# Side work of a state-space scan: the order of VectorE's, ScalarE's and TensorE's instructions within a step is changed

## Chip, cores and metric

One core of a Trainium2 chip runs the whole program. The metric is the device time of one execution in microseconds; three executions are shown. Lower is better.

## What is computed

The reference is one inference step of a hybrid encoder layer: 1024 prompt tokens and 8 sequences of 16 sample tokens (T = 1152 rows in all, 9 chunks of 128). After a norm and one combined projection come a Mamba-2 state-space branch, a windowed attention branch, their gated merge, and a PEER expert layer. Only the state-space branch matters here:

```
decay = exp(where(causal, seg, -inf))            # seg from the cumulated decays
cb = einsum("blgn,bsgn->blsg", cc, bc)
y = einsum("blsgr,bsgrp->blgrp", cb[..., None] * decay, xc)
y = y + einsum("blgn,bgrpn->blgrp", cc, h) * exp(acum)[..., None]
h = exp(acum[:, -1])[..., None, None] * h + einsum("blgn,blgrp->bgrpn", bc, to_end[..., None] * xc)
...
y = y + d_skip * xs
y = y * silu(z)
y = y * rsqrt(mean(y * y, axis=-1) + EPS)        # per group of 256 columns
```

There are 32 heads in 8 groups of 4. The branch gives the normalized outputs, the last state of the prompt and the states of the 8 samples.

## The kernel before

The program is a row of phases, one after the other: front, projection, ssd_groups (the state-space stage), attention, branches, and the expert phase, which takes by far the longest. The change is inside ssd_groups.

That stage loops over the 8 groups of heads; a pair of groups is one turn of a loop, with the first and the last turn written out. Every engine has a function group(i, s, before, nxt), which walks over the 9 chunks c = 0 to 8 (LAST = 8, the samples) of group (i, s). Three things are interwoven in each step c:

- The scan itself, two chunks deep. prepare(c+1) on TensorE turns the chunk's x and B (lines 760 to 762) and cumulates the decays (767). VectorE's before_scan(c+1) adds the mask and scales x (1041, 1036); ScalarE's decays(c+1) takes the exponentials (875, 880, 883); GpSimd scales C (990); VectorE's masked(c+1) multiplies the decay matrix (1058) and so releases mt. Then scan(c) on TensorE (801 to 808) makes the outputs and the new state, and VectorE's after_scan(c) updates the running state hp (1084, 1085) and writes the outputs y (1068). prepare of the next group's chunk 0 needs vg_ready, which the copy of the group's decays sets (1026).
- The rest of the group before ("before"): four pairs of sample states, for each of which ScalarE makes masked rows (rows_of, 895), TensorE two products (states, 821) and VectorE an update (update_states, 1101 and 1105); squares of the gated output (900), their sum (add_squares, 1023), variances (830), roots (911), reciprocals (1000), spread (842) and normalize (1010). Their steps are given by small tables.
- Six gate products with 24 matmuls each (gates, 779) for a later phase, in the steps 0, 1, 3, 5, 6 and 7. ScalarE copies each out of its single PSUM bank psF (take_gates, 924) before the next may begin. VectorE makes the remainders of their weights (rest_of_gate_weights, 1019).

Each engine runs its instructions in the order in which they are written; what ties them together are semaphores. SyncE loads inputs: the gate inputs zT once var_r is there, the states h0 once the earlier ones are stored (hs_st), gate weights once the remainder is made (fw_lo). At the end of a group VectorE's gated (1112) multiplies y by z.

Of the kernel before, what the change touches and what calls it, by code (L numbers as in the profile page):

```python
# [11 lines left out]
P = 128  # L12
# [3 lines left out]
NB, TS = 8, 16  # L16
# [39 lines left out]
ALU = mybir.AluOpType  # L56
ACT = mybir.ActivationFunctionType
AX = mybir.AxisListType
ds = bass.ds
START = 1  # L60
# [563 lines left out]
def ssd_groups(nc, io, per, scr, vec, h):  # L624
# [8 lines left out]
    with ExitStack() as ctx:  # L633
# [55 lines left out]


        GATES = {0: 0, 1: 1, 3: 2, 5: 3, 6: 4, 7: 5}
        VAR_AT, SPREAD, USED = PAIRS, {5: (0, 2), 6: (2, NV)}, {6: (0, 1), 7: (2,)}

        def over_groups(eng, group):

# [51 lines left out]
        def _(pe):  # L747
# [64 lines left out]
            def states(i, s, p):  # L812

                g, n = i * 2 + s, (i * 2 + s) * PAIRS + p
                pe.wait_ge(bkb_r, n + 1 + START)
                if p < 2:
                    pe.wait_ge(used_r, g * NV + START)
                else:
                    pe.wait_ge(state_r, n - 1 + START)
                for e in range(2):  # L820
                    last = mm(psR[:, p % 2, e * W:(e + 1) * W], bkb[:, p % 2, e], xe_own[:], start=True, stop=True)
                last.then_inc(state_mm, 1)
# [22 lines left out]
            def group(i, s, before, nxt):  # L845
                for c in range(NT):
                    following = after_step(i, s, c, nxt)
                    if following:
                        prepare(*following)
                    if before and c < PAIRS:  # L850
                        states(*before, c)
                    if before and c == VAR_AT:
                        variances(*before)
                    if c in GATES:
                        gates(i, s, GATES[c])
                    if before and c in SPREAD:
                        spread(*before, *SPREAD[c])
                    scan(i, s, c)

            prepare(0, 0, 0)  # L860
# [7 lines left out]
        def _(act):  # L868
# [69 lines left out]
            def group(i, s, before, nxt):  # L938
                for c in range(NT):
                    following = after_step(i, s, c, nxt)  # L940
                    if following:
                        decays(*following)
                    if before:
                        if c < PAIRS - 1:
                            rows_of(*before, c + 1, before is OPENING)
                        if c == 0:
                            squares(*before)
                        if c == VAR_AT:
                            roots(*before)
                            store_states(*before)  # L950
                        if c == 7:
                            store_y(*before)
                    if c == 1:
                        round_gate_weights(i, s, 1, before is None)
                    if c == 6 and nxt:
                        round_gate_weights(*nxt, 0)
                    if c in GATES:
                        take_gates(i, s, GATES[c])
                    if c == LAST:
                        rows_of(i, s, 0, before is None)  # L960
                        store_last_state(i, s)

            round_gate_weights(0, 0, 0, True)
            decays(0, 0, 0)
            over_groups(act, group)
            rows_of(*FINAL, 1)
            squares(*FINAL)
            for p in range(2, PAIRS):
                rows_of(*FINAL, p)
# [23 lines left out]
        def _(dve):  # L993
# [28 lines left out]
                dve.wait_ge(sq_r, i * 2 + s + 1 + START)  # L1022
                v.tensor_tensor(sq[:, 0], sq[:, 0], sq[:, 1], ALU.add).then_inc(sum_r, 1)

            def decays_of(i, s):
                v.tensor_copy(vg[:, s].rearrange("p k t r -> p (k t r)"), vec[:, ds(i * 2 + s, 1)].rearrange("p g k t r -> p (g k t r)")).then_inc(vg_ready[s], 1)

            def scalars_of(ch, i, s):
                g = i * 2 + s
                ch.step(v.tensor_copy(sg[:, s, 0], skip[:, ds(g, 1)].rearrange("p g j -> p (g j)")))  # L1030
                ch.link(v.tensor_copy(sg[:, s, 1], gain[:, ds(g, 1)].rearrange("p g j -> p (g j)")))

            def before_scan(i, s, c):

                q, u, ms, at = chunk(i, s, c)
                scaled = lambda out, kind: v.tensor_tensor(
                    out.rearrange("p (r d) -> p r d", d=HD), psT[:, q, 0:W].rearrange("p (r d) -> p r d", d=HD),
                    vg[:, s, kind, c].unsqueeze(2).to_broadcast([P, R, HD]), ALU.mult)
                dve.wait_ge(cum[q], u + 1 + START)
                dve.wait_ge(y_r[q], u + START)  # L1040
                v.tensor_tensor(seg[:, q], psA[:].rearrange("p (r l) -> p r l", r=R),
                                neg[ms].unsqueeze(1).to_broadcast([P, R, P]), ALU.add).then_inc(seg_r[q], 1)
                dve.wait_ge(tr[q], u + 1 + START)
                dve.wait_ge(s_r[q], u + START)
                if c == 0:
                    dve.wait_ge(vg_ready[s], i + 1 + START)
                if c == LAST:
                    dve.wait_ge(state_mm, (i * 2 + s) * PAIRS + START)
                scaled(xdt[:, q], 2)
                scaled(xe_own[:] if c == LAST else xe[:, q], 3).then_inc(xdt_r[q], 1)  # L1050
# [9 lines left out]
            def after_scan(ch, i, s, c):  # L1060

                q, u, ms, at = chunk(i, s, c)
                g = i * 2 + s
                dve.wait_ge(y_r[q], u + 1 + START)

                def outputs():
                    for j in range(2):
                        ins = v.scalar_tensor_tensor(out=y[:, s, j, at], in0=xT[:, s, j, at], scalar=sg[:, s, 0, j:j + 1],
                                                     in1=psY[:, q, j * P:(j + 1) * P], op0=ALU.mult, op1=ALU.add)
                    ins.then_inc(y_read[q], 1)  # L1070

                if c == 0:
                    dve.wait_ge(x_in[s], i * 64 + 64 + START)
                    dve.wait_ge(y_st[s], i * 16 + START)
                    dve.wait_ge(s_r[q], u + 1 + START)
                    outputs()
                    dve.wait_ge(hp_st, g * 16 + START)
                    v.tensor_copy(hp[:], psY[:, q, 256:512]).then_inc(h_done[q], 1)
                elif c < LAST:
                    hv = hp[:].rearrange("p (r d) -> p r d", d=HD)  # L1080
                    pq, n = previous(i, s, c)
                    dve.wait_ge(h_done[pq], n + START)
                    dve.wait_ge(s_r[q], u + 1 + START)
                    ch.link(v.tensor_tensor(hv, hv, ea[:, q, :, P - 1:P].to_broadcast([P, R, HD]), ALU.mult))
                    v.tensor_tensor(hp[:], hp[:], psY[:, q, 256:512], ALU.add).then_inc(h_done[q], 1)
                    outputs()
                else:
                    outputs()
                    dve.wait_ge(ea_r[q], u + 1 + START)
                    v.tensor_copy(ea_own[:].unsqueeze(3), ea[:, q].rearrange("p r (b t) -> p b r t", t=TS)[:, :, :, TS - 1:TS]).then_inc(h_done[q], 1)  # L1090

            def update_states(i, s, p):

# [20 lines left out]
            def group(i, s, before, nxt):  # L1114
                ch = Steps(dve, chain, PER, i, before=2 + s * PER // 2)
                for c in range(NT):
                    following = after_step(i, s, c, nxt)
                    if following:
                        before_scan(*following)
                    if before:  # L1120
                        if c < PAIRS:
                            update_states(*before, c)
                        if c == 1:
                            add_squares(*before)
                        if c == VAR_AT + 1:
                            reciprocals(*before)
                        for n in USED.get(c, ()):
                            normalize(*before, n)
                    if c == 3:
                        rest_of_gate_weights(i, s, 1)  # L1130
                    if nxt:
                        if c == 4:
                            decays_of(*nxt)
                        if c == 7:
                            rest_of_gate_weights(*nxt, 0)
                        if c == LAST:
                            scalars_of(ch, *nxt)
                    if following:
                        masked(*following)
                    after_scan(ch, i, s, c)  # L1140
                    if c == LAST:
                        gated(i, s)

            dve.wait_ge(small, 32 + START)
            decays_of(0, 0)
            scalars_of(Steps(dve, chain), 0, 0)
            rest_of_gate_weights(0, 0, 0)
            before_scan(0, 0, 0)
# [1581 lines left out]
```

## Time and profile before

| what | value |
|---|---|
| median of 3 executions | 4882.42 us |
| lowest and highest | 4878.4 and 4890.81 us |
| the profiled execution | 4882.42 us |
| its span | 4880.6 us |
| granted TensorE clock over the span | 0.956 |
| TensorE busy | 4496.4 us (92%) |
| VectorE busy | 3562.2 us (73%) |
| ScalarE busy | 1821.0 us (37%) |
| GpSimd busy | 1509.6 us (31%) |

The profiled execution is one of the three, and the span is the time between its first and its last instruction. Busy shares are means over phases with different limits; the stage of the change takes about a tenth of the span. The granted clock is given as a share of TensorE's full rate of 2.4 GHz; 0.50 is its lower level, 1.2 GHz.

### The profile page before, as it was taken

Reading aid. Unit: us, or ns where it says so; the run is one execution under the profiler, and the core shown is the slowest. Engines: PE = TensorE matmul, PEld = TensorE weight load, DVE = VectorE, ACT = ScalarE, POOL = GpSimd, SP = SyncE. Lnnn points to the kernel's source line nnn. Section 1 sums busy time; section 2 is a strip of 40 time slices with the busy share of each in tenths; the row PEclk is TensorE's granted clock in tenths of the full one; section 3 lists DMA queues with packets and bytes.
Section 4 is the critical chain, followed back from the end, with each engine's and each line's share of the span. In section 5 each row is a group of like instructions: output and inputs, shape, how many; then the busy total and the mean of one; then the engine's idle time right before and its main releaser. Section 6 shows DMA issues by size and latency. Waiting matters only on the chain. (4 is left out here: it accounts for less than half of the span.)

```text
span 4880.6 us, 82865 instructions
## 1 busy us (share of the span) xinstructions
PE 4496.4 (92%) x28631; PEld 4181.8 (86%) x28631; DVE 3562.2 (73%) x6760; ACT 1821.0 (37%) x3801; POOL 1509.6 (31%) x1358
## 2 busy tenths in 40 slices
PE   7999999799989899969885769999999999999996
PEld 5999999799975589968875669999999999999995
DVE  3101555476756523447999979999999999999998
ACT  3111333244435531234444963333333333333332
POOL 0000000011110000000000017777777777777773
PEclk9999999899987799989997999999999999999998
DMA  4232222344433244337995569999999999999996
GB/s 164 107 137 100 82 91 87 124 140 142 144 109 68 53 168 166 140 125 290 353 342 199 196 235 363 360 376 374 368 377 372 376 370 375 371 377 377 376 369 246
DMA packets 350785, 1170.20 MB, mean 240 GB/s; under 512 B 40128, under 2 KB 91456, under 8 KB 344256
## 3 DMA queue, kind: packets, MB, share of 16 engines
q0 software_dynamic: 147456, 536.94, 29.3%
q1 hardware_dynamic: 160480, 483.07, 27.6%
q10 hardware_dynamic: 42720, 148.52, 8.1%
q8 instruction: 74, 1.21, 0.1%
q14 instruction: 55, 0.45, 0.0%
HBM read 971.20 MB, written 197.46 MB: 239 GB/s over the span
## 5 line engine op out<-in xcount | busy, mean ns | idle before, releaser
L2284 POOL DMA_INDIRECT ex_vr<-in_expert_v,ex_at x512 | 631.0, 1232 | 234.9 <-issue 154.4
L2471 DVE SCALAR_TENSOR_TENSOR ex_acc_rows<-ex_vr,ex_wt,ex_acc_rows 128x1024 f32<-128x1024 f32 x512 | 649.1, 1277 | 1.8 <-DMA ex_vr<-in_expert_v,ex_at 0.6
L2282 POOL DMA_INDIRECT ex_ur<-scr_u_rows,ex_at x512 | 562.8, 1099 | 282.3 <-issue 118.1
L2463 DVE SCALAR_TENSOR_TENSOR ex_ur<-ex_ur,h_rows 128x1024 f32<-128x1024 f32 x512 | 616.2, 1217 | 26.6 <-DMA ex_ur<-scr_u_rows,ex_at 25.9
L2276 POOL COPY ex_at<-picked_at 128x4 uint32 x128 | 101.9, 796 | 1473.0 <-POOLq L125 1472.5
L990 POOL TENSOR_TENSOR sd_cts<-sd_cT,sd_ea 128x512 f32<-128x512 f32 x72 | 98.6, 1370 | 1262.4 <-ACT sd_ea L880 1262.4
L2294 PE MATMUL ex_ps<-hd_hi,ex_u_hi 128*128 128x320 f32 x2048 | 469.6, 311 | 20.9 <-PEq L125 16.5
L2294 PE MATMUL ex_ps<-hd_lo,ex_u_hi 128*128 128x320 f32 x2048 | 469.4, 311 | 0.0
L2294 PE MATMUL ex_ps<-hd_hi,ex_u_lo 128*128 128x320 f32 x2048 | 468.3, 310 | 0.0
L2385 ACT ACTIVATE ex_gel<-ex_dot 128x1 f32<-128x1 f32 x512 | 103.6, 202 | 894.1 <-DVE ex_ur L2463 894.1
L479 DVE TENSOR_TENSOR pr_w_lo<-pr_w,pr_w_hi 128x1024 fp32r<-128x1024 f32 x56 | 68.6, 1226 | 489.4 <-ACT pr_w_hi L475 489.4
L2294 PEld LDWEIGHTS ex_ps<-hd_hi,ex_u_hi 128*128 128x128 f32 x2048 | 343.5, 189 | 21.6 <-issue 17.8
L2314 PE MATMUL ex_pv<-ex_g_hi,ex_v_hi 128*128 128x320 f32 x1024 | 329.0, 321 | 19.3 <-DVE ex_acc L2457 18.8
L2294 PEld LDWEIGHTS ex_ps<-hd_lo,ex_u_hi 128*128 128x128 f32 x2048 | 344.9, 189 | 0.0
L2294 PEld LDWEIGHTS ex_ps<-hd_hi,ex_u_lo 128*128 128x128 f32 x2048 | 344.2, 189 | 0.0
L331 PE MATMUL pr_ps<-h_hi,pr_w_hi 128*128 128x384 f32 x1392 | 320.6, 338 | 13.2 <-DVE h_lo L304 10.0
L331 PE MATMUL pr_ps<-h_lo,pr_w_hi 128*128 128x384 f32 x1392 | 317.6, 335 | 0.0
L331 PE MATMUL pr_ps<-h_hi,pr_w_lo 128*128 128x384 f32 x1392 | 317.4, 335 | 0.0
L2314 PE MATMUL ex_pv<-ex_g_lo,ex_v_hi 128*128 128x320 f32 x1024 | 317.0, 310 | 0.0
L2314 PE MATMUL ex_pv<-ex_g_hi,ex_v_lo 128*128 128x320 f32 x1024 | 315.5, 308 | 0.0
L331 PEld LDWEIGHTS pr_ps<-h_hi,pr_w_hi 128*128 128x128 f32 x1392 | 248.2, 189 | 18.9 <-issue 14.9
L2457 DVE TENSOR_TENSOR ex_acc<-ex_acc,ex_pv 128x320 f32<-128x320 f32 x512 | 244.5, 478 | 8.1 <-PE ex_pv L2314 7.4
(361 smaller groups left out, 11174.1 us busy)
## 6 DMA issues: line engine op xcount, KB each, us to landing
pk_raw_u<-in_expert_u SPq DMA_DIRECT2D x128, 512.0 KB, 6.6
scr_u_rows<-pk_rows_u ACTq DMA_DIRECT2D x128, 512.0 KB, 6.2
ex_u<-in_expert_u SPq DMA_DIRECT2D x128, 512.0 KB, 6.7
ex_v<-in_expert_v SPq DMA_DIRECT2D x128, 512.0 KB, 8.4
scr_gate<-gt_stage SPq DMA_DIRECT2D x10, 4096.0 KB, 12.6
ex_gate<-scr_gate SPq DMA_DIRECT2D x32, 1280.0 KB, 8.9
pr_w<-in_w_main SPq DMA_DIRECT2D x58, 512.0 KB, 4.6
scr_xbc<-pr_out ACTq DMA_DIRECT2D x32, 576.0 KB, 3.8
```

The costliest lines, as they stand in the source:

```text
L331: last = nc.tensor.matmul(ps[:, c, 0:CW], w[a][:, k], x[b][:, k, c * CW:(c + 1) * CW], start=(k == 0 and (a, b) == SPLIT[0]), stop=(k == k ...
L479: nc.vector.tensor_tensor(w2[1][:, s], w[:, s], w2[0][:, s].bitcast(F32), ALU.subtract).then_inc(w_lo[s], 1)
L990: nc.gpsimd.tensor_tensor(cts[:, q], cT[:, s, at].unsqueeze(1).to_broadcast([P, R, P]), ea[:, q], ALU.mult).then_inc(cts_r[q], 1)
L2276: nc.gpsimd.tensor_copy(at_now[:, h], at[:, :, ds(b * 2 + h, 1)].rearrange("p s j -> p (s j)")).then_inc(now_r, 1)
L2282: nc.gpsimd.indirect_dma_start(out=ur[:, s], out_offset=None, in_=scr["u_rows"], in_offset=by).then_inc(ur_in[s], 16)
L2284: nc.gpsimd.indirect_dma_start(out=vr[:, s], out_offset=None, in_=io["expert_v"].rearrange("j i d -> (j i) d"), in_offset=by).then_inc(vr_ ...
L2294: last = nc.tensor.matmul(ps[:, c, 0:HW], u2[x][:, e, k], hd[y][:, k, c * HW:(c + 1) * HW], start=(k == 0 and (x, y) == SPLIT[0]), stop=(k ...
L2314: last = nc.tensor.matmul(pv[:, 0:HW], v2[x][:, e, d * P:(d + 1) * P], g2[y][:, r, e, c * HW:(c + 1) * HW], start=(e == 0 and (x, y) == SP ...
L2385: nc.scalar.activation(gel[:, m:m + 1], dot[:, m:m + 1], ACT.Gelu_apprx_tanh).then_inc(gel_r, 1)
L2457: v.tensor_tensor(acc[:, j // 2, a:a + HW], acc[:, j // 2, a:a + HW], pv[:, 0:HW], ALU.add).then_inc(sum_r, 1)
L2463: v.scalar_tensor_tensor(out=ur[:, s], in0=ur[:, s], scalar=1.0, in1=rows[:, s], op0=ALU.mult, op1=ALU.mult, accum_out=dot[:, m:m + 1]).th ...
L2471: v.scalar_tensor_tensor(out=acc_g[:, s], in0=vr[:, s], scalar=wt[:, m:m + 1], in1=acc_g[:, s], op0=ALU.mult, op1=ALU.add).then_inc(row_r[ ...
```

## The change

The same instructions are issued in another order. On VectorE, after_scan(c) and masked(c+1) come ahead of the group's side work of that step, and not behind it; inside after_scan the outputs come ahead of the state. The sample states' products and updates are in the steps 1, 2 (two pairs) and 3 rather than 0, 1, 2 and 3; the first pair's rows are made in step 0 rather than in the last step of the group before; the reciprocals, spread and normalizing come a step or half a step earlier; the decays of the next group are copied in step 7 rather than in step 4.

```diff
-        VAR_AT, SPREAD, USED = PAIRS, {5: (0, 2), 6: (2, NV)}, {6: (0, 1), 7: (2,)}
+        STATES = {1: (0,), 2: (1, 2), 3: (3,)}
+        MASKS = {0: (0, 1), 1: (2,), 2: (3,)}
+        VAR_AT, SPREAD, USED = 4, {5: (0, 2), 6: (2, NV)}, {5: (0, 1), 6: (2,)}
...
 # TensorE, group()
-                    if before and c < PAIRS:
-                        states(*before, c)
-                    if before and c == VAR_AT:
-                        variances(*before)
+                    if before:
+                        for p in STATES.get(c, ()):
+                            states(*before, p)
+                        if c == VAR_AT:
+                            variances(*before)
+                        if c in SPREAD:
+                            spread(*before, *SPREAD[c])
                     if c in GATES:
                         gates(i, s, GATES[c])
-                    if before and c in SPREAD:
-                        spread(*before, *SPREAD[c])
                     scan(i, s, c)
...
 # ScalarE, group()
-                        if c < PAIRS - 1:
-                            rows_of(*before, c + 1, before is OPENING)
+                        for p in MASKS.get(c, ()):
+                            rows_of(*before, p, before is OPENING)
...
                     if c == LAST:
-                        rows_of(i, s, 0, before is None)
                         store_last_state(i, s)
...
 # VectorE
-            def decays_of(i, s):
-                v.tensor_copy(vg[:, s]..., vec[:, ds(i * 2 + s, 1)]...).then_inc(vg_ready[s], 1)
-
             def scalars_of(ch, i, s):
                 g = i * 2 + s
+                v.tensor_copy(vg[:, s]..., vec[:, ds(g, 1)]...).then_inc(vg_ready[s], 1)
                 ch.step(v.tensor_copy(sg[:, s, 0], ...))
                 ch.link(v.tensor_copy(sg[:, s, 1], ...))
+                dve.wait_ge(vg_ready[s], i + 1 + START)
...
 # VectorE, after_scan()
                 dve.wait_ge(y_r[q], u + 1 + START)
+                if c < LAST:
+                    dve.wait_ge(s_r[q], u + 1 + START)
                 if c == 0:
                     dve.wait_ge(x_in[s], i * 64 + 64 + START)
                     dve.wait_ge(y_st[s], i * 16 + START)
-                    dve.wait_ge(s_r[q], u + 1 + START)
-                    outputs()
+                (the two outputs of line 1068, then_inc(y_read[q], 1), for every c)
+                (then, as before: the copy of ea for LAST, the copy of hp for c == 0, else state times decay and plus the new state)
...
 # VectorE, group()
                     if following:
                         before_scan(*following)
+                    after_scan(ch, i, s, c)
+                    if following:
+                        masked(*following)
                     if before:
-                        if c < PAIRS:
-                            update_states(*before, c)
                         if c == 1:
                             add_squares(*before)
-                        if c == VAR_AT + 1:
+                        for p in STATES.get(c, ()):
+                            update_states(*before, p)
+                        if c == VAR_AT:
                             reciprocals(*before)
                         for n in USED.get(c, ()):
                             normalize(*before, n)
                     if c == 3:
                         rest_of_gate_weights(i, s, 1)
-                    if nxt:
-                        if c == 4:
-                            decays_of(*nxt)
-                        if c == 7:
-                            rest_of_gate_weights(*nxt, 0)
-                        if c == LAST:
-                            scalars_of(ch, *nxt)
-                    if following:
-                        masked(*following)
-                    after_scan(ch, i, s, c)
+                    if c == 7 and nxt:
+                        rest_of_gate_weights(*nxt, 0)
+                        scalars_of(ch, *nxt)
                     if c == LAST:
                         gated(i, s)
```

## Rows read from the trace of the kernel before

**Rows 1.** Page of the profile, busy time, share and instructions of each engine.
```profile
PE 4496.4 (92%) x28631; PEld 4181.8 (86%) x28631; DVE 3562.2 (73%) x6760; ACT 1821.0 (37%) x3801; POOL 1509.6 (31%) x1358
```

**Rows 2.** Windows: one group, then the stage; length, busy per engine, granted clock, DMA.
```profile
1053.00:1116.00 63.00, 62.96 (x515) 58.42 (x514) 43.95 (x91) 27.48 (x70) 11.69 (x9) 0.97 0.40 138
919.50:1441.00 521.50, 508.99 (x4134) 469.21 (x4134) 355.48 (x729) 232.89 (x591) 98.63 (x72) 0.98 0.38 132
```

**Rows 3.** Waits by engine, 1000 to 1368 us: total us, times, longest.
```profile
PE sd_psT L760 <- issue: 3.1, 1, 3.1
...
DVE sd_h L1084 <- PE sd_psY L808: 45.3, 30, 2.5
```

**Rows 4.** Timeline of TensorE in that group: start us, us, line, tiles, count.
```profile
1056.41 0.53 PE L779 MATMUL sd_psF<-h_hi,sd_gate_w_hi 128*128 128x384 f32 x1
...
1062.47 0.38 PE L760 MATMUL sd_psT<-const,sd_xT 128*128 128x128 f32 x2
...
1063.91 1.03 PE L821 MATMUL sd_psR<-sd_xe_own,sd_bkb 128*128 128x256 f32 x4
1064.87 0.45 PE L803 MATMUL sd_psY<-sd_cts,sd_h 128*64 128x128 f32 x4
...
1076.41 2.07 PE L830 MATMUL sd_psR<-const,sd_zT 128*128 128x1 f32 x18
...
1105.66 0.38 PE L760 MATMUL sd_psT<-const,sd_xT 128*128 128x128 f32 x2
```

**Rows 5.** Timeline of VectorE in that group.
```profile
1058.52 2.22 DVE L1023 TENSOR_TENSOR sd_zT<-sd_zT 128x1152 f32<-128x1152 f32 x1
...
1062.77 0.42 DVE L1084 TENSOR_TENSOR sd_h<-sd_h,sd_ea 128x256 f32<-128x256 f32 x1 [1.43 <-PE sd_psY L808]
...
1064.11 0.69 DVE L1041 TENSOR_TENSOR sd_seg<-sd_psA,const 128x512 f32<-128x512 f32 x1
...
1065.38 0.68 DVE L1101 TENSOR_TENSOR sd_h<-sd_h,sd_ea_own 128x512 f32<-128x512 f32 x1
1066.10 0.69 DVE L1105 TENSOR_TENSOR sd_h<-sd_h,sd_psR 128x512 f32<-128x512 f32 x1
1067.53 0.69 DVE L1058 TENSOR_TENSOR sd_seg<-sd_seg,sd_psT 128x512 f32<-128x512 f32 x1 [0.74 <-ACT sd_seg L883]
...
1072.02 2.09 DVE L1019 TENSOR_TENSOR sd_gate_w_lo<-sd_gate_w,sd_gate_w_hi 128x1024 fp32r<-128x1024 f32 x1
...
1077.88 0.22 DVE L1026 COPY sd_vec<-decay_vec 128x144 f32 x1
...
1093.72 2.71 DVE L1010 SCALAR_TENSOR_TENSOR sd_y<-sd_y,sd_skip_gain,sd_psR 128x512 f32<-128x512 f32 x4
...
1102.06 1.23 DVE L1019 TENSOR_TENSOR sd_gate_w_lo<-sd_gate_w,sd_gate_w_hi 128x1024 fp32r<-128x1024 f32 x1 [0.21 <-DVE sd_y L1010]
```

**Rows 6.** Timeline of ScalarE in that group.
```profile
1053.27 0.68 ACT L895 ACTIVATE sd_bkb<-sd_bk_own,const 128x128 f32<-128x128 f32 x2
1053.85 2.11 ACT L900 ACTIVATE sd_zT<-sd_y 128x2304 f32<-128x2304 f32 x1
1055.87 0.46 ACT L924 COPY sd_gate_out<-sd_psF 128x384 f32<-128x384 f32 x1
...
1080.01 1.28 ACT L911 ACT_TABLE_LOAD   x1
1081.30 0.27 ACT L911 ACTIVATE sd_rs<-sd_psR,eps 128x9 f32<-128x9 f32 x1
```

**Rows 7.** Windows around and behind two waits, and behind the variances.
```profile
926.80:930.30 3.50, 3.48 (x15) 3.50 (x16) 2.04 (x4) 1.03 (x4) 1.27 (x1) 0.57 1.02 415
1080.00:1083.50 3.50, 3.50 (x17) 3.45 (x16) 2.40 (x6) 1.55 (x2) 0.19 (x1) 0.52 0.89 271
1175.50:1182.50 7.00, 5.43 (x21) 5.10 (x22) 4.37 (x6) 0.85 (x3) 0.01 (x1) 0.51 0.53 171
```
**Rows 8.** Timeline of TensorE, the first group's second chunk; in brackets its wait.
```profile
926.82 2.05 PE L767 MATMUL sd_psA<-const,sd_vec 128*128 128x128 f32 x8 [3.23 <-ACT sd_ea L880]
```

More of the change, by code:

```diff
@@ L965, in _ @@
             over_groups(act, group)
-            rows_of(*FINAL, 1)
+            for p in range(2):
+                rows_of(*FINAL, p)
             squares(*FINAL)
@@ L1023, in add_squares @@
                 v.tensor_tensor(sq[:, 0], sq[:, 0], sq[:, 1], ALU.add).then_inc(sum_r, 1)
-            def decays_of(i, s):
-                v.tensor_copy(vg[:, s].rearrange("p k t r -> p (k t r)"), vec[:, ds(i * 2 + s, 1)].rearrange("p g k t r -> p (g k t r)")).then_inc(vg_ready[s], 1)
             def scalars_of(ch, i, s):
                 g = i * 2 + s
+                v.tensor_copy(vg[:, s].rearrange("p k t r -> p (k t r)"), vec[:, ds(g, 1)].rearrange("p g k t r -> p (g k t r)")).then_inc(vg_ready[s], 1)
                 ch.step(v.tensor_copy(sg[:, s, 0], skip[:, ds(g, 1)].rearrange("p g j -> p (g j)")))
                 ch.link(v.tensor_copy(sg[:, s, 1], gain[:, ds(g, 1)].rearrange("p g j -> p (g j)")))
+                dve.wait_ge(vg_ready[s], i + 1 + START)
             def before_scan(i, s, c):
@@ L1044, in before_scan @@
                 dve.wait_ge(s_r[q], u + START)
-                if c == 0:
-                    dve.wait_ge(vg_ready[s], i + 1 + START)
                 if c == LAST:
@@ L1064, in after_scan @@
                 dve.wait_ge(y_r[q], u + 1 + START)
[L1066 to L1070, printed above, removed]
+                if c < LAST:
+                    dve.wait_ge(s_r[q], u + 1 + START)
                 if c == 0:
@@ L1074, in after_scan @@
                     dve.wait_ge(y_st[s], i * 16 + START)
-                    dve.wait_ge(s_r[q], u + 1 + START)
-                    outputs()
+                for j in range(2):
+                    ins = v.scalar_tensor_tensor(out=y[:, s, j, at], in0=xT[:, s, j, at], scalar=sg[:, s, 0, j:j + 1],
+                                                 in1=psY[:, q, j * P:(j + 1) * P], op0=ALU.mult, op1=ALU.add)
+                ins.then_inc(y_read[q], 1)
+                if c == LAST:
+                    dve.wait_ge(ea_r[q], u + 1 + START)
+                    v.tensor_copy(ea_own[:].unsqueeze(3), ea[:, q].rearrange("p r (b t) -> p b r t", t=TS)[:, :, :, TS - 1:TS]).then_inc(h_done[q], 1)
+                    return
+                if c == 0:
                     dve.wait_ge(hp_st, g * 16 + START)
                     v.tensor_copy(hp[:], psY[:, q, 256:512]).then_inc(h_done[q], 1)
-                elif c < LAST:
+                else:
                     hv = hp[:].rearrange("p (r d) -> p r d", d=HD)
@@ L1082, in after_scan @@
                     dve.wait_ge(h_done[pq], n + START)
-                    dve.wait_ge(s_r[q], u + 1 + START)
                     ch.link(v.tensor_tensor(hv, hv, ea[:, q, :, P - 1:P].to_broadcast([P, R, HD]), ALU.mult))
                     v.tensor_tensor(hp[:], hp[:], psY[:, q, 256:512], ALU.add).then_inc(h_done[q], 1)
[L1086 to L1090, printed above, removed]
             def update_states(i, s, p):
@@ L1144, in _ @@
             dve.wait_ge(small, 32 + START)
-            decays_of(0, 0)
             scalars_of(Steps(dve, chain), 0, 0)
```

## The prediction

> **What bounds the stage now.** I read the page's busy shares first: TensorE is the busiest engine of the program [rows 1]. The change touches one function, the state-space stage (ssd_groups, about 919 to 1441 us of the trace, granted clock 0.98), so I cut one group of heads out of it by windows: 63.00 us long, TensorE busy 62.96, VectorE 43.95, ScalarE 27.48 [rows 2]. Ends of matmuls are modelled, so "busy" alone proves little; the waits settle it. Over 368 us of steady state TensorE waited once, 3.1 us, for nothing that the profile names, and for no other engine [rows 3]. VectorE in the same stretch sat 45.3 us before line 1084, for the matmul that ends a scan. So TensorE's own stream is the limit, and each wait put into it is added to the end. VectorE's 19 us of idle time per group are the currency: they cost nothing as long as its results are early.
>
> The next question is how early. The timeline of TensorE between two scans without a gate product in between shows it [rows 4]: prepare starts at 1062.47, the pair of state products at 1063.91 (so prepare takes 1.44) and the next scan at 1064.87 (the pair takes about 0.9). VectorE's timeline beside it [rows 5]: it begins line 1084 at 1062.77, 0.30 after TensorE has left the scan, and the three steps of after_scan (state times decay, plus the new state, outputs) take until 1064.11, 1.34 in whatever order. The mask product of the next chunk (line 1058) takes 0.69, 0.60 until the next instruction can follow. A state update is 0.72 + 0.69, the sum of squares 2.2, the remainder of gate weights 1.23 when undisturbed, a pair of normalizing operations of 512 columns half of 2.71, the copy of the decays 0.22.
>
> **What the change does, part by part.** No arithmetic instruction is added or removed; all cost is order. Call E(c) the time at which TensorE leaves scan(c) and goes on. In the kernel before, VectorE does its side work (state updates, squares, gate remainder, normalizing) before masked and after_scan of the step, while the scan is still running. Afterwards it first waits for the scan in after_scan, then does masked, and only then the side work. So all side work starts at E(c) + 0.30 + 1.34 + 0.60 = E(c) + 2.24. TensorE asks for its results in the next step, right behind prepare, at E(c) + 1.44. Six places in a group meet this:
>
> (A) Step 7 to 8. Line 1026 (decays of the next group) moves from step 4 to the end of step 7, behind the gate remainder. prepare(next, 0) waits for it with all that is queued on TensorE. Ready at 2.24 + 1.23 + 0.22 = 3.7; TensorE is there at 0: wait 3.7 per group that has a successor. Now this copy stands 28 us ahead of its use (1077.88 against 1105.66) [rows 4, 5]. If the gate remainder runs at the 2.09 that the one at 1072.02 took, the wait is 4.6.
>
> (B) Step 1. TensorE's gate product 1 waits until ScalarE has copied product 0 out. ScalarE's chain in step 0 is masks, squares 2.11, copy 0.46, ending at 1056.33; the product began at 1056.41 [rows 4, 6], so this is already just in time. The change adds a second pair of masks (0.58 from one start to the next group) in front of it, and masked now stands ahead of the long gated, which makes before_scan(1) and with it ScalarE 0.6 later; and TensorE comes 0.9 earlier, since states(0) has moved out of step 0. Wait 0.58 + 0.6 + 0.9 = 2.1.
>
> (C) Step 2. states(2) is now directly behind states(1) and waits for update 0, which VectorE does behind add_squares at step 1: 2.24 + 2.2 + 0.72 + 0.69 = 5.8. TensorE is there after prepare and states(1), 1.44 + 0.9 = 2.3: wait 3.5.
>
> (D) Step 3. states(3) waits for update 1: 2.24 + 1.41 = 3.65 against 1.44: wait 2.2.
>
> (F) Step 4. variances waits for update 3: the same sum, 2.2.
>
> (G) Step 5. spread has moved ahead of the gate product and waits for the reciprocals. From E(3): VectorE finishes update 3 at 3.65 and the gate remainder at 4.9, starts before_scan(5), and the decays are done 3.42 later (1064.11 to 1067.53), 8.3; table load 1.28 and root 0.27 with what lies between, 9.9; reciprocal 10.1. TensorE: variances from 3.65 for 2.0, scan(4) 1.6, prepare 1.44: 8.7. Wait 1.4.
>
> (H) Step 6. spread(2) waits for the first normalizing pair: 2.24 + 1.35 = 3.6 against 1.44: wait 2.15.
>
> Sum per group 3.7 + 2.1 + 3.5 + 2.2 + 2.2 + 1.4 + 2.15 = 17.2. B to H occur in the seven groups with a predecessor, A in the seven with a successor: 7 x 17.2 = 121. In group 0 nothing of a predecessor is pending; there only steps 2 and 4, which have no gate product, meet mt: 0.30 + 1.34 + 0.69 - 1.44 = 0.9 each, 1.8. Together 122 us.
>
> Costed at nothing: the DMA queue of SyncE. Its gate inputs wait for variances and its state input for the states' store, both some 5 to 10 us later in the group, and the gate weights' loads behind the gate remainder of step 3 move likewise, but they are used only from the last step on; in the group shown variances start at 1076.41 and the last scan follows after 1105.66, about 29 us later [rows 4]. If that cover were gone the last scan would wait. The final tail keeps its order. GpSimd waits for exponentials alone. The outputs now wait for line 808 too, which after_scan needed anyway within the same 0.30.
>
> **The clock.** Waits have a second price. Behind the wait of 3.23 us that ended at 926.82 the next 3.5 us had a granted 0.57; the 7.0 us from 1175.5, around and behind the one wait of 3.1 us [rows 3], had 0.51, so the 1.2 GHz level; and in the group of rows 2 the variances (eighteen one-column instructions in 2.07) were followed by 3.5 us at 0.52 although nothing waited [rows 4, 7, 8]. Half rate for 3.5 us costs about 1.7 us of dense stream. I count such a drop for the three places that have a gap of over 3 us or the variances behind a wait (A, C, F), and none for the waits of about 2: 7 x 3 x 1.7 = 36, less the 2 that the variances cost now. That makes 34. Bounds: nothing, if the drops fall into stretches in which TensorE waits anyway; 7 x 6 x 1.7 = 71 if every wait but G brings one; and twice that for A, by the 7 us case, another 12. The nearest rows are the two waits of 3 us, so I take 34.
>
> The Trainium skill ("TensorE: Matmul & The Clock Gate", HAM oscillation) describes a stream broken by a wait in each tile, which starts at half rate each time anew. By that rule all six waits would count, and the sum would be 122 + 71 rather than 122 + 34. The trace agrees for waits of 3 us [rows 7, 8] and shows none of 2 us in this stage.
>
> Total: 122 + 34 = 156 us. The profiled execution took 4882.42 (span 4880.6 and 1.8 around it), which is also the median of the three: 4882.4 + 156 = 5038 us.
>
> **Rivals.**
> 1. Waits as computed, clock hardly touched. For it: in the low stretches TensorE would partly wait anyway, and G and D absorb a slow prepare. 4882 + 122 = 5004, 4985 to 5015.
> 2. Every wait brings a drop, some of them long. For it: six gaps in 80 us, no undisturbed stretch over 15 us. 122 + 71 + 12: 5087, to 5110.
> 3. The waits absorb each other: a late scan lets VectorE catch up, and only A and C, where extra work lies in the chain, are real: 7 x 7.2 = 50, plus 24 for the clock: 4957. Against it: VectorE's side work hangs on the same E(c) that starts TensorE's step, so it cannot get ahead.
> 4. Not slower. One mechanism: TensorE's 63 us per group hold hidden gaps (ends are modelled), and the new waits only fill them. It decides if these gaps are as long as the waits, 2 us behind each prepare. Price 0, time 4882; with the earlier spread a few us could even be gained. Against it: 1062.47, 1063.91, 1064.87 follow each other with no room [rows 4].
>
> **How the numbers follow.** Forecast (5015 to 5075) 0.50; rival 1 0.20; rival 2 0.14; rival 3 0.12; rival 4 0.04, of which half within the bound and half a gain. The time is that of the forecast, 5038. The range takes rival 1 whole, half of rival 3 and most of rival 2: 4960 to 5095. 0.3% of this kernel is 15 us; that is about what a measurement can tell from no change. Faster 0.02, same 0.02, slower 0.96.
>
> **What would show it.** In the profile after: the stage longer by 150 us and every other stage unchanged. TensorE's waits by name: line 760 for sd_vec line 1026, about 26 in all (7 times 3.7); line 821 for sd_h line 1105, 7 x 5.7 = 40; line 830 for line 1105, 15; line 842 for the reciprocal and for line 1010, 25; line 779 for ScalarE's copy out, 15. A group takes 80 us of waits and work at full clock, 85 with the drops. VectorE's wait for the scan grows by what its side work no longer covers. Granted clock of the stage falls from 0.98 to about 0.9. Wrong would be: no named wait at one of the six places (its term falls), a group of under 75 us (rival 3), or a clock as high as now (rival 1).

## The result

The changed kernel takes 5049.2 us (median of four, 5035.6 to 5052.1), the kernel before 4880.4 in the same comparison: ratio 1.0326, 95% interval 1.0303 to 1.035. The medians are 169 us apart; the ratio rests on 21 executions of the changed kernel (5018 to 5055 us) and gives 3.3%, about 159 us. The forecast was 156 us, range 4960 to 5095. The profiled execution took 5048.9 with a span of 5047.1.

The page of the profile after says where to look first: TensorE is as busy as the clock lets it be, but its share has fallen.

```profile
PE 4563.4 (90%) x28631; PEld 4229.5 (84%) x28631; DVE 3546.2 (70%) x6760; ACT 1821.4 (36%) x3801; POOL 1509.0 (30%) x1358
```

TensorE executes as many matmuls as before [rows 1]. To measure the stage I take the time from its first matmul to the first of the attention stage, since both are plain in any trace: 920.0 to 1469.4 before, 549.4 us, and 920.4 to 1633.3 after. These are the windows (length, busy time per engine, granted clock, DMA): first the stage in the kernel before, then what lies ahead of the stage and the stage itself in the kernel after:

```profile
920.00:1469.40 549.40, 516.80 (x4169) 476.56 (x4169) 358.96 (x736) 234.57 (x594) 98.63 (x72) 0.96 0.38 133
```
```profile
0.00:919.50 919.50, 863.45 (x5060) 818.28 (x5060) 317.75 (x539) 247.72 (x288) 4.85 (x6) 0.97 0.31 111
920.40:1633.30 712.90, 587.09 (x4169) 529.94 (x4169) 344.24 (x736) 234.94 (x594) 92.36 (x72) 0.87 0.29 102
```

The stage has grown by 163.5 of the 166.5 us of span. The stages ahead of it are unchanged (clock 0.97 in both, TensorE busy 862.65 us before and 863.45 after), and from the attention stage to the end it is 3413.8 us against 3411.2. TensorE's busy time in the stage has grown by 70 us with the same work, and the granted clock has fallen from 0.96 to 0.87: that is about the price of the clock (the ends of matmuls are modelled, so it is not exact), and the rest, 163.5 - 70 = 93, is idle time. The idle time has names. These are TensorE's waits from 930 to 1600 us in the kernel after, which leaves out the stage's first and last steps (total us, times, longest); before there was one in 368 us [rows 3]:

```profile
PE sd_psR L823 <- DVE sd_h L1101: 31.1, 14, 2.5
PE sd_psR L832 <- DVE sd_h L1101: 14.8, 7, 2.2
PE sd_psR L844 <- DVE sd_y L1013: 14.5, 7, 2.1
PE sd_psT L762 <- DVE sd_vec L1030: 14.1, 4, 3.6
PE sd_psT L762 <- issue: 13.3, 4, 3.5
PE sd_psF L781 <- ACT sd_gate_out L927: 3.4, 4, 1.4
PE sd_psR L844 <- DVE sd_rs L1003: 3.1, 6, 0.7
...
PE sd_psY L805 <- DVE sd_seg L1058: 1.4, 2, 0.7
```

Line 823 is C and D, 832 is F, 844 is H and G, 781 is B and 805 the two waits of group 0. Of the eight at line 762 (for four the profile names no releaser) seven are A, about 24 us, and one of some 3 stood in the kernel before too [rows 3]. With two small ones they make 99 us, 96 of them new. The 93 us of idle time agree with that. The timeline of TensorE in two steps of one group shows C and then D; the numbers in brackets are the waits:

```profile
1184.86 1.03 PE L823 MATMUL sd_psR<-sd_xe_own,sd_bkb 128*128 128x256 f32 x4
1188.43 1.10 PE L823 MATMUL sd_psR<-sd_xe_own,sd_bkb 128*128 128x256 f32 x4 [2.53 <-DVE sd_h L1101]
...
1195.79 1.10 PE L823 MATMUL sd_psR<-sd_xe_own,sd_bkb 128*128 128x256 f32 x4 [1.52 <-DVE sd_h L1101]
```

The first pair of state products runs at once, the second stands until VectorE has made its update. VectorE's side of A, in its timeline: it sits idle for 3.16 us until the scan of step 7 has ended, and only then come outputs, state, mask product, gate remainder and the copy that TensorE needs:

```profile
1153.50 0.60 DVE L1071 SCALAR_TENSOR_TENSOR sd_y<-sd_xT,sd_skip_gain,sd_psY 128x128 f32<-128x128 f32 x2 [3.16 <-PE sd_psY L810]
1154.02 0.42 DVE L1085 TENSOR_TENSOR sd_h<-sd_h,sd_ea 128x256 f32<-128x256 f32 x1
1154.47 0.42 DVE L1086 TENSOR_TENSOR sd_h<-sd_h,sd_psY 128x256 f32<-128x256 f32 x1
1154.81 0.68 DVE L1058 TENSOR_TENSOR sd_seg<-sd_seg,sd_psT 128x512 f32<-128x512 f32 x1
1155.41 1.22 DVE L1022 TENSOR_TENSOR sd_gate_w_lo<-sd_gate_w,sd_gate_w_hi 128x1024 fp32r<-128x1024 f32 x1
1156.55 0.23 DVE L1030 COPY sd_vec<-decay_vec 128x144 f32 x1
```

What follows on TensorE is the other half of the loss: prepare, which takes 1.44 at full clock [rows 4], and the last scan with its 16-column matmuls run at the lower level. Its timeline and the window around it:

```profile
1156.83 0.69 PE L762 MATMUL sd_psT<-const,sd_xT 128*128 128x128 f32 x2 [3.44 <-DVE sd_vec L1030]
...
1157.95 1.92 PE L769 MATMUL sd_psA<-const,sd_vec 128*128 128x128 f32 x8
1159.79 1.92 PE L803 MATMUL sd_psY<-sd_cts,sd_h 128*64 128x16 f32 x18
...
1166.68 0.69 PE L762 MATMUL sd_psT<-const,sd_xT 128*128 128x128 f32 x2
```
```profile
1156.80:1170.50 13.70, 13.67 (x104) 13.12 (x105) 5.19 (x11) 1.92 (x6) 1.28 (x1) 0.54 0.15 49
```

From prepare to the end of the last scan it is 9.9 us. TensorE is busy for all of the 13.7 us of this window at a granted 0.54. By windows of half a microsecond such a stretch of 13.5 to 14 us stands behind four of the seven A's in this kernel; behind the other three it is 3 to 3.5 us, once two of them.

### The profile page after: what moved, and what is told of

It is laid out like the page before. It is cut to its first block and busy times, and to the rows that moved or that the text cites. A ratio compares the mean times of both kernels' runs of the same rounds, so it can differ in the third digit from the quotient of the medians.

```text
span 5047.1 us, 82861 instructions
## 1 busy us (share of the span) xinstructions
PE 4563.4 (90%) x28631; PEld 4229.5 (84%) x28631; DVE 3546.2 (70%) x6760; ACT 1821.4 (36%) x3801; POOL 1509.0 (30%) x1358
## 5 line engine op out<-in xcount | busy, mean ns | idle before, releaser
L1071 DVE SCALAR_TENSOR_TENSOR sd_y<-sd_xT,sd_skip_gain,sd_psY 128x128 f32<-128x128 f32 x144 | 43.6, 345 | 307.9 <-PE sd_psY L810 255.7
```

## The experiments

All kernels are variants of the two; each was timed against the kernel before on the same chip. "Stage" is the length defined above, from one profile each, and ratios are to the kernel before with their 95% interval. The rest of the span, outside the stage, is between 4328 and 4347 us in these profiles, so a small difference is read better from the stage than from the ratio. The unused matmuls of the filled kernels are extra work whose result nothing reads.

| kernel | ratio | interval | stage us | clock in it |
|---|---|---|---|---|
| before | 1 | | 549.4 | 0.96 |
| changed | 1.0326 | 1.0303 to 1.0350 | 712.9 | 0.87 |
| changed, once more | 1.0328 | 1.0311 to 1.0346 | 709.9 | 0.88 |
| changed, decays early | 1.0264 | 1.0245 to 1.0282 | 676.3 | 0.90 |
| changed, wait A filled | 1.0281 | 1.0264 to 1.0298 | 686.4 | 0.92 |
| changed, A, C, D, F, H filled | 1.0243 | 1.0226 to 1.0260 | 666.4 | 0.95 |
| changed, side work first | 1.0157 | 1.0134 to 1.0180 | 630.7 | 0.89 |
| side work first, A filled | 1.0120 | 1.0102 to 1.0139 | 603.8 | 0.96 |
| side work first, dense before last scan | 1.0196 | 1.0179 to 1.0213 | 635.1 | 0.93 |
| side work first, decays early | 1.0076 | 1.0060 to 1.0093 | 587.3 | 0.93 |
| before, with the changed tables | 1.0021 | 1.0009 to 1.0032 | 558.9 | 0.96 |
| changed, one state pair per step | 1.0306 | 1.0289 to 1.0323 | 699.4 | 0.86 |
| the same, squares in step 2 | 1.0279 | 1.0262 to 1.0296 | 684.3 | 0.86 |

**The changed kernel again.** 

> The changed kernel once more, on the chip of this call: how far two profiles of one kernel differ in the stage, and its ratio beside those of the experiments. Stage 712.9 within 5 us; ratio 1.030 to 1.035.

The stage differs by 3.0 us between two profiles of one kernel, so differences of stages are taken as good to a few us. The same waits are there, and again four of the seven A's have a long stretch behind them; this time one A, of 3.63 us, has none at all.

**Decays early.**

```diff
+            (decays_of(i, s) as in the kernel before, and decays_of(0, 0) ahead of the loop)
...
-                v.tensor_copy(vg[:, s]..., vec[:, ds(g, 1)]...).then_inc(vg_ready[s], 1)
...
+                    if c == 4 and nxt:
+                        decays_of(*nxt)
```

> The changed kernel, with one part undone: the copy of the next group's decays is back in step 4, so place A has no wait. Waits theory with clock: the seven waits of 3.4 us (24 us) go, and with them the half-rate stretch of about 13.5 us behind each of them, which costs TensorE 6 to 7 us each (about 45): some 65 us less than the changed kernel, about 4985. Waits alone (clock a small item, as the prediction's 1.7 per drop has it): 24 + 12 less, 5013. Rival 3 (waits absorb each other): the time is lost elsewhere again, 5040 or more.

The stage fell by 36.6 us, not 65. The waits at line 762 went (one of 3.3 is left, as in the kernel before), but two others grew in their place:

```profile
PE sd_psF L781 <- ACT sd_gate_out L927: 8.9, 6, 1.8
PE sd_psY L803 <- DVE sd_seg L1060: 7.6, 8, 2.2
```

B was 3.4 us, and the last scan's wait for mt, 0.9 each as the prediction computes it for steps without a gate product, had been 2.2 in all. A's wait had covered both. So of 36.6 us some 24 are A's waits, less 5.5 and 5.4 for these two, which leaves about 23 for the clock. The long stretch stood behind four of the seven A's and not behind each, as the expectation has it. By its number alone the run suits "waits and 1.7 per drop" as well; the next one separates the two.

**Wait A filled.** TensorE gets work that nobody needs while it would wait.

```diff
+            def filler(out, j, n):
+                for _ in range(n):
+                    mm(out, fw2[0][:, j, 0], h[0][:, 0, 0:CW], start=True, stop=True)
...
-                if c == 0:
-                    pe.wait_ge(x_in[s], i * 64 + 64 + START)
-                    pe.wait_ge(vg_ready[s], i + 1 + START)
...
                 pe.wait_ge(mt_r[q], u + START)
+                if c == 0:
+                    if not first:
+                        filler(psT[:, q, 0:CW], 1, 18)
+                    pe.wait_ge(x_in[s], i * 64 + 64 + START)
+                    pe.wait_ge(vg_ready[s], i + 1 + START)
```

> The changed kernel, with 18 matmuls of 384 columns (0.173 us each, 3.1 us, result not used) put on TensorE in front of the wait for the decays, so that the wait stays and the engine isn't idle in it. Clock theory: the half-rate stretch behind the wait goes and the wait doesn't, so the kernel with more work is faster, by about 40 us: 5009. If the clock is a small item: no change or up to 12 us less, 5037 to 5049.

26.5 us less in the stage, with more work and the wait just as long (18 x 0.173 of matmuls and 0.3 of waiting): less than the 40 forecast, more than twice the 12 that 1.7 per drop allows. By the ratios it is 22 us, and the two intervals do not meet. The long stretches at half rate are gone. B grew to 8.2 here too (3.4 before), so the clock alone gave back somewhat more than 26.5. That idle time of TensorE costs again when it ends is shown.

**All five waits filled.**

```diff
+                            if p >= 2:
+                                pe.wait_ge(f_out, ...)
+                                filler(psF[:, 0:CW], 0, 14 if p == 2 else 11)
                             states(*before, p)
                         if c == VAR_AT:
+                            pe.wait_ge(f_out, ...)
+                            filler(psF[:, 0:CW], 0, 11)
                             variances(*before)
+                        if c == 6:
+                            pe.wait_ge(f_out, ...)
+                            filler(psF[:, 0:CW], 1, 11)
```

> The changed kernel, with unused matmuls of 384 columns in front of each of the waits A, C, D, F and H, sized to each wait (18, 14, 11, 11, 11). It splits the loss: the waits stay, the clock is kept up. By the waits that the profile of the changed kernel lists (about 100 us) the time should be 4980 to 4990, so that about 65 us of the loss were the clock; by the prediction's split (122 of waits, 34 of clock) 5010 to 5015. If the half rate has another cause than the waits, nothing is gained: 5049 or above.

The stage fell by 46.5, the clock in it rose to 0.95, nearly the 0.96 of the kernel before. 117 us of the 163.5 remain. The filled time is 7 x 65 x 0.173 = 79. TensorE's idle time is 20 us above that of the kernel before (B is 8.2 instead of 3.4 in the changed kernel), and its busy time without the filled matmuls is 18 above (613.7 - 79 - 516.8): that makes the 117. Not all of the 18 need be clock; the granted clock alone loses 0.05 x 666 = 33 us instead of 0.04 x 549 = 22, which is 11. The clock's whole price in the changed kernel is then the 46.5, the 11 to 18 that the fills left, and the 6 of waits that they uncovered (79 + 20 - 93): 63 to 70, an estimate that fits the 70 of its busy time. The time itself (5006) lies between the two forecasts.

**Side work first.** The order of VectorE within a step is put back, everything else stays changed.

```diff
                         before_scan(*following)
-                    after_scan(ch, i, s, c)
-                    if following:
-                        masked(*following)
                     if before:
                         (squares, updates, reciprocals, normalizing)
+                    after_scan(ch, i, s, c)
+                    if following:
+                        masked(*following)
```

> The changed kernel, but VectorE does its side work (squares, state updates, reciprocals, normalizing) ahead of after_scan and masked again; all tables and the copy of the decays stay as changed. Waits theory: C, D, F and H vanish (about 60 us of waits and the clock behind them), A stays with its clock (24 + 45), perhaps with some of B: 4950 to 4970. Rival 3 (only A and C are real, D, F and H absorb each other): 24 + 12 for A alone stay, 4920. If the order on VectorE isn't the cause but the later steps of the tables are: no change, 5049.

82.2 us less; 1.0157 of 4890.6 is 4967. C, D, F and H have left the list of waits. A is there, and G has grown:

```profile
PE sd_psT L762 <- DVE sd_vec L1030: 14.1, 4, 3.6
PE sd_psT L762 <- issue: 12.2, 4, 3.5
PE sd_psR L844 <- DVE sd_rs L1003: 10.4, 8, 1.8
```

So D, F and H were real, against rival 3: 60 us of waits are gone, G has taken 7 back, and the other 29 are the clock by this sum. Behind five of the seven A's the half-rate stretch is 13.5 us or longer (the expectation of the next experiment says each, which is too many); one of them in a window of this kernel:

```profile
1058.50:1072.50 14.00, 14.00 (x104) 13.45 (x104) 6.38 (x11) 1.92 (x6) 1.27 (x1) 0.51 0.16 51
```

**Side work first, A filled.** The two edits above together.

> Side work first, with the wait at A kept but filled by 18 unused matmuls. The profile of side work first has a half-rate stretch of 13.5 to 14 us behind each A, and few others. If the wait brings it on and the narrow matmuls of the last scan keep it so long, the fill takes it away: stage 630.7 less 28 to 40, 591 to 603. If the last scan falls to half rate by itself, nothing is gained: 631.

26.9 less (603.8, just above the forecast): the same as 26.5 in the other surroundings, so 3.8 us of clock for each of seven waits. The ratios say 18 and 22 us, 2.6 to 3.1 each; they are blunter, as the time outside the stage is in them, and the intervals of this pair just overlap. The last scan doesn't fall to half rate by itself.

**Dense work behind the wait.** The wait stays empty; the 18 matmuls stand between prepare and the last scan.

```diff
+                    if c == LAST and nxt:
+                        pe.wait_ge(f_out, ...)
+                        filler(psF[:, 0:CW], 1, 18)
                     scan(i, s, c)
```

> Side work first again (stage 630.7, half-rate stretches of 13.5 to 14 us behind each A), with 18 unused matmuls of 384 columns put behind the wait, between prepare and the last scan, so the wait itself stays empty. If the narrow matmuls of the last scan keep the clock low once the wait has lowered it, the dense ones bring it back and most stretches shrink to 3.5 to 7 us; TensorE gains some 4 to 6 us per group and pays 3.1 (6.2 where they run at half rate) for the unused ones: stage 620 to 650. If the wait alone sets the length, the stretches stay at 13.5 us and the stage is 630.7 + 7 x 5 = 665.

Behind all seven A's the stretch is now 3 to 3.5 us long; without the dense matmuls five of them were 13.5 or more. In this kernel, behind one wait and then through the last scan:

```profile
1061.00:1064.50 3.50, 3.50 (x16) 3.50 (x15) 1.35 (x3) 0.00 (x0) 0.00 (x0) 0.51 0.45 150
1064.50:1075.00 10.50, 10.50 (x115) 10.07 (x115) 4.34 (x7) 1.92 (x6) 1.29 (x1) 1.00 0.04 14
```

So the wait lowers the clock, and what TensorE does next decides how long it stays low: with the dense matmuls in front of it the last scan runs at full rate. It doesn't pay: the stage is 635.1 against 630.7, by the ratios the kernel is 0.4% slower. The matmuls cost 7 x 3.1 = 22 us, and B is 8.1 instead of 2.8, now that the scan is no longer slow.

**Side work first and decays early.** Left of the change are the tables, and masked behind after_scan.

> The changed kernel with both parts undone: side work ahead of after_scan and masked, and the decays' copy in step 4. Left are the tables, and masked behind after_scan. As the tables-only kernel, plus the wait for mt in the last step (0.30 + 1.34 + 0.69 - 1.44 = 0.9 in eight groups) and 0.9 twice in group 0, plus B later by 0.6: 10 to 14 us above the tables-only kernel, stage 575 to 590. If A's clock loss is as large as its fill made it look (26 to 31 us) this is 50 to 55 us below the 630.7 of side work first; by 1.7 per drop, 36.

**Tables only.** The kernel before with STATES, MASKS, SPREAD and USED of the changed one.

```diff
-        VAR_AT, SPREAD, USED = PAIRS, {5: (0, 2), 6: (2, NV)}, {6: (0, 1), 7: (2,)}
+        STATES = {1: (0,), 2: (1, 2), 3: (3,)}
+        MASKS = {0: (0, 1), 1: (2,), 2: (3,)}
+        VAR_AT, SPREAD, USED = 4, {5: (0, 2), 6: (2, NV)}, {5: (0, 1), 6: (2,)}
...
```

> The kernel before, with the changed tables alone (two pairs of states in step 2, rows, spread and normalizing earlier); VectorE's side work stays ahead of masked and after_scan, the decays in step 4. C, D, F, H and A should not arise. B should, at full clock: a second pair of masks 0.58 and TensorE 0.9 earlier, 1.5 in seven groups, 10 us; G a bit over 1 us in seven, 8 to 10 us: stage 549.4 + 15 to 25, so 565 to 575, the kernel 0.3 to 0.5% slower than before. Rival: the tables are the main cause, over 620. Rival 4 (gaps swallow it): 549.

Tables alone: 9.5 us, under the forecast of 15 to 25. Its list of waits has B and G as computed in kind, B at 6.9 where 10 was forecast and G at 3.2, well under the 8 to 10:

```profile
PE sd_psF L781 <- ACT sd_gate_out L927: 6.9, 6, 1.4
...
PE sd_psR L844 <- DVE sd_rs L1003: 3.2, 8, 0.6
```

Mask behind after_scan on top of them: 28.4 us (587.3), where 10 to 14 were forecast. The wait for mt came as computed (7.6 in all), but G went to 10.3. In this kernel the gate remainder of step 3 also stands behind after_scan and masked, and with it everything up to the reciprocals, which fits; no run takes that part alone. The clock fell to 0.93: behind four of the seven waits of 0.7 to 0.9 us ahead of the last scan a half-rate stretch of 7 to 10 us begins about 2 us later, within that scan (1053.8 to 1060.6 in one group, granted 0.50), and the kernel without these waits (side work first, A filled) has none there. So even a short wait can bring it where the scan of short matmuls follows. It is 43.4 below side work first, which is A: some 24 of waits, less 5.4 for the mt wait that shows instead, and about 25 of clock. That lies between the two forecasts, 36 by 1.7 per drop and 50 to 55 by the larger clock loss.

From the kernel before the four steps add up: tables 9.5, mask product behind after_scan 28.4, decays late 43.4, side work behind the scan 82.2, in all 163.5. The split holds for this order of undoing: with the side work behind the scan, decays late cost 36.6.

**One state pair per step.**

```diff
-        STATES = {1: (0,), 2: (1, 2), 3: (3,)}
-        MASKS = {0: (0, 1), 1: (2,), 2: (3,)}
+        STATES = {0: (0,), 1: (1,), 2: (2,), 3: (3,)}
+        MASKS = {0: (1,), 1: (2,), 2: (3,)}
...
                     if c == LAST:
+                        rows_of(i, s, 0, before is None)
...
```

> The changed kernel, but with one pair of sample states in each of the steps 0 to 3 and the first pair's rows in the last step, as before; all else as changed. By the chain of the prediction states(2) and states(3) then need updates that are a whole step old, so C and D vanish (31 us listed) with their clock (about 15), and B with them, while A, F and H keep their lengths: the stage 45 to 55 us shorter than the changed one's 712.9, so 660 to 668. Rival 3 says that D is absorbed anyway, so only C's 17 and its clock go: 685. If the order on VectorE alone makes C and D, whatever the table: 713.

Missed: 699.4. C and D are gone from the list, and a wait has taken their place in step 3, 2.4 us in each of seven groups. The timelines of TensorE and VectorE in this kernel:

```profile
1181.84 0.39 PE L764 MATMUL sd_psT<-sd_cT,sd_bT 128*128 128x128 f32 x2
1184.64 1.13 PE L769 MATMUL sd_psA<-const,sd_vec 128*128 128x128 f32 x8 [2.41 <-ACT sd_ea L883]
```
```profile
1179.68 1.35 DVE L1026 TENSOR_TENSOR sd_zT<-sd_zT 128x1152 f32<-128x1152 f32 x1
1180.95 0.69 DVE L1097 TENSOR_TENSOR sd_h<-sd_h,sd_ea_own 128x512 f32<-128x512 f32 x1
1181.67 0.69 DVE L1101 TENSOR_TENSOR sd_h<-sd_h,sd_psR 128x512 f32<-128x512 f32 x1
1182.28 0.68 DVE L1043 TENSOR_TENSOR sd_seg<-sd_psA,const 128x512 f32<-128x512 f32 x1
```

The decays' matmuls write the one bank that ScalarE's exponentials of the chunk before still have to read. Those wait for before_scan (line 1043 and the two behind it), which waits behind squares and an update.

**Squares in step 2.** The same kernel with the sum of squares a step later.

```diff
-                        if c == 1:
+                        if c == 2:
                             add_squares(*before)
```

> The kernel with one pair of states per step, which has a new wait of 2.4 us in step 3 (the decays' matmuls wait for the exponentials of the chunk before, which wait for before_scan, which stands behind squares and an update on VectorE). Here the sum of squares (1.35) moves from step 1 to step 2, where a gate product covers it. If VectorE's order is the cause, that wait falls from 2.4 to about 1.05 in seven groups, 9.5 us of waits and some clock: stage 680 to 690 against 699.4. If ScalarE's own chain sets it, 699.

684.3, and the wait in the same place is 1.15, where 2.41 less 1.35 was due:

```profile
1179.54 1.13 PE L769 MATMUL sd_psA<-const,sd_vec 128*128 128x128 f32 x8 [1.15 <-ACT sd_ea L883]
```

VectorE's order is the cause of that wait too.

## Why the prediction was right, and where it was not

The bound was read rightly, the places too (the prediction says six and lists seven; its sum has all seven): TensorE's own stream sets the stage, and what it waits for is added to the end. Side work first takes 82 us off by the order of VectorE's instructions alone. Rival 4 (hidden gaps) is out, and so is rival 3 for F and H, which keep their full lengths, and for D, which keeps most of it.

Point by point, predicted against listed in the changed kernel:

- A, 26 us: 24. The step is right.
- C and D, 24.5 and 15.4: 31.1 together, 2.5 and 1.5 in the group shown. The sum of squares takes 1.35 in the new order and not the 2.22 that it took before [rows 5]; the gate remainders take 1.22 on the mean, 1.55 before. Before, the slow ones ran beside a product of GpSimd; that this is the cause wasn't tested. D is 2.1 in the three groups without a low stretch behind C, and 1.5 to 1.8 in three of the four with one, in which TensorE comes later.
- F, 15.4: 14.8. H, 15: 14.5. Group 0, 1.8: 1.4. Right.
- B, 15: 3.4. The chain is real, as 6.9 with the tables alone and 8.9 without A show, but where the low clock behind A lasts, TensorE comes to B late enough that ScalarE is done: with the dense matmuls ahead of the last scan it is 8.1. The prediction summed it as if the others weren't there.
- G, 10: 3.1. In part for the same reason, behind the variances: with side work first it is 1.8 in groups without a low stretch there and 0.5 at most in those with one. But with all five waits filled it stays under 0.9 even where there is no such stretch, so what else shortens it is open.
- The clock, 34: 63 to 70, by the fills and by the busy time. The step that failed is the term of A, 1.7 us for each drop, 12 us in all: two pairs of kernels measure 26.5 and 26.9 in the stage, 3.8 each. The prediction had the 7.0 us stretch in its rows [rows 7] and used it only as a bound; it didn't ask what TensorE does behind the wait. There the last scan follows with its short matmuls, and the stretch is 13.5 to 14 us as often as not. The clock behind H was counted at nothing, and each H is followed by 3 to 3.5 us at the lower level. By half the length of the stretches, which is an estimate from above, H costs up to 12 us, F up to 17 (three of its seven stretches are 7 us long) where 12 was said, and C up to 7 where 12 was said.

Waits oversized by 26 us (122 for 96) and a clock undersized by 29 to 36 cancelled. That is luck: the total, 156 for 163.5 in the stage and 159 to 169 in the whole kernel, looks better than its terms. Rival 1, a clock hardly touched, is out, and rival 2 (every wait brings a drop, 71 and 12) has a clock too large and waits too long. A group takes 88.7 and 85.3 us in the trace after (starts of gated at 1079.35, 1168.00 and 1253.26), where 85 was said. The clock of the stage was said to be 0.9 and is 0.87; that stage includes its last steps and the change of phase, for which 0.96 was the value before.

A low stretch, of 3 us or more, begins at or behind A, F and H in each of the seven groups and behind C in four of them; this is the one behind C's wait of 2.53, in a window of the kernel after. None begins behind D's 1.5 to 2.1 us, although F and H are no longer. The Trainium skill ("TensorE: Matmul & The Clock Gate", HAM oscillation) has a stream broken by a wait in each tile that starts at half rate each time anew. Its case is a wait long enough to bring the clock down, and to count all six waits by it was the prediction's own step. The trace agrees in the kernel after for A, F and H, for C in four groups of seven and for D in none.

```profile
1189.90:1193.50 3.60, 3.60 (x23) 2.98 (x19) 1.14 (x4) 2.26 (x8) 1.27 (x1) 0.53 0.00 0
```

What stays open: why A is followed by a long stretch in some groups and by a short one in others, why waits of 2.1 us bring a drop at F and H and not at D, and whether GpSimd is what made squares slow before.

## What to carry to other kernels

When one engine is saturated, the others' idle time is a schedule: work that waits for nothing belongs ahead of the instruction that waits, not behind it, on an engine that runs in order. A wait put into a saturated TensorE can cost its own length and then a half-rate stretch behind it. In these runs that stretch was long only where a scan of short matmuls came next; look at which matmuls come next before you price it. Waits in one ring are not a sum: undo one and look at the list again, as another one shows itself in its place.

## What the runs showed of the hardware

Unused matmuls in a wait made the kernel faster: 18 in each of seven groups, 26.5 us less in the stage. A wait of 3.4 us with 16-column matmuls behind it left 13.7 us at a granted 0.54, and with 3.1 us of dense 384-column matmuls in between 3.5 us at 0.51 and then 10.5 us at 1.00, through the same scan.
